# The last quarter of the final down projection, token-major on top of transposed residuals, with row sums on ScalarE, and longer distances in the norm queues

## The diff under test

The last quarter of the last layer's down projection no longer adds into xT. For each block of 128 tokens and each half of 512 features, four transposes put the residual into a PSUM bank and four matmuls with the activations as the stationary side add the down projection on top. ScalarE squares the bank and sums the rows in the same instruction, DVE adds the two sums and epsilon, GpSimd takes the power, and one block later DVE scales out of the bank and the block is stored. The final norm's square, add and row-sum steps are gone, as is `fin_store`. The other norms get 14 steps instead of 12, with four steps instead of two between a pair's sum and its matmul, and three sum buffers; in `hq` there are more empty places around `dia` and `bc`. The first FFN chunk does four hidden blocks for j 0 to 2 before it touches j 3, and its ring and next-weight loads are issued accordingly later. The loads of sgB move ahead of A for j 3, and the transposes `lnt` 0 and 1 of the conv branch each move to an earlier place.

```diff
--- before.py
+++ after.py
@@ -242,10 +242,11 @@
     wsT = alloc("wsT", [128, 4, 128], BF16)
     wpl = alloc("wpl", [128, 2, 128], BF16)
     dF = alloc("dF", [128, 4, 128], F32)
-    sqr = [alloc("sqr%d" % i, [128, NT], BF16) for i in range(2)]
+    sqr = [alloc("sqr%d" % i, [128, NT], BF16) for i in range(3)]
     r1 = alloc("r1", [128, 16], F32)
     r2 = alloc("r2", [128, 16], F32)
-    rF = alloc("rF", [128, 16], F32)
+    rF = alloc("rF", [128, 24], F32)
+    epsc = alloc("epsc", [128, 8], F32)
     bnv = alloc("bnv", [128, 48], F32)
     bna = alloc("bna", [128, 4, 16], F32)
     xT = alloc("xT", [128, 8, S], F32)
@@ -308,7 +309,7 @@
                for j in range(NJ)] for h in range(min(2, nseq))]
     gFB = AT("gFB", 94208, [128, D], F32)
     osA = [AT("osA%d" % i, o, [128, D], F32) for i, o in enumerate((114688, 118784, 122880, 86016, 90112))]
-    osB = [AT("osB%d" % i, o, [128, D], F32) for i, o in enumerate((77824, 81920, 86016, 90112, 104640))]
+    junk = [AT("junk%d" % i, 126976 + 1024 * i, [128, NT], BF16) for i in range(2)]
     osF = [AT("osF%d" % i, 28672 + 4096 * i, [128, D], F32) for i in range(8)]
 
     quads = [nc.alloc_psum_tensor("quad%d" % i, [128, 2048], F32) for i in range(2)]
@@ -572,6 +573,7 @@
     pool(lambda e: e.tensor_copy(out=identb[:], in_=identF[:]), [bC], [bC])
     pool(lambda e: e.memset(onesb[:], 1.0), [], [bC])
     pool(lambda e: e.memset(mhalf[:], -0.5), [], [bC])
+    pool(lambda e: e.memset(epsc[:], RMS_EPS), [], [bC])
     pool(lambda e: e.memset(ocS[:], 1.0 / 1024.0), [], [bC])
     load_w_a(0)
     dma("sync", pv[:], pv_d, [], [bPV])
@@ -617,10 +619,12 @@
                                        base=0, channel_multiplier=-1), [bb_], [bb_])
 
     sq_rr = [0]
+    sm_rr = [0]
 
     def norm_closures(s, l, j, rt, kind, with_xb, xbv=False):
         st = {}
         sqs = {}
+        sms = {}
         br = B("r", kind, j)
 
         def sq(k):
@@ -631,20 +635,25 @@
 
         def add(p):
             a, b = sqs[2 * p], sqs[2 * p + 1]
-            tt(sqr[p % 2][:], sqa[a][:], sqa[b][:], ALU.add, [sqa[a].b(), sqa[b].b()], [B("sqr", p % 2)])
+            i = sm_rr[0] % len(sqr)
+            sm_rr[0] += 1
+            sms[p] = i
+            tt(sqr[i][:], sqa[a][:], sqa[b][:], ALU.add, [sqa[a].b(), sqa[b].b()], [B("sqr", i)])
 
         def stat(p):
             if p == 0:
                 st["bk"], st["bb"] = next_bank()
             bk, bb = st["bk"], st["bb"]
 
-            def fn(e, bk=bk, p=p):
+            i = sms[p]
+
+            def fn(e, bk=bk, p=p, i=i):
                 ins = None
                 for q in range(4):
-                    ins = e.matmul(bk[:, q:q + 1], sqr[p % 2][:, q * 128:(q + 1) * 128], ocS[:, 0:1],
+                    ins = e.matmul(bk[:, q:q + 1], sqr[i][:, q * 128:(q + 1) * 128], ocS[:, 0:1],
                                    start=(p == 0 and q == 0), stop=(p == 3), skip_group_check=True)
                 return ins
-            P.add("tensor", fn, reads=[B("sqr", p % 2), bC], writes=[bb])
+            P.add("tensor", fn, reads=[B("sqr", i), bC], writes=[bb])
 
         def mkxb(k):
             if xbv or k % 2 == 0:
@@ -659,18 +668,18 @@
                                            in1=mhalf[:, 0:4], op=ALU.pow), [br, bC], [br])
 
         def step(i):
-            if i >= 5 and i % 2 == 1:
-                stat((i - 5) // 2)
+            if i >= 7 and i % 2 == 1:
+                stat((i - 7) // 2)
             if i < 8:
                 if with_xb:
                     mkxb(i)
                 sq(i)
             if i >= 3 and i % 2 == 1 and i <= 9:
                 add((i - 3) // 2)
-            if i == 11:
+            if i == 13:
                 fin()
-        for i in range(12):
-            push(lambda i=i: step(i), (kind, s, l, j) if i == 11 else None, nq if kind == "r2" else None)
+        for i in range(14):
+            push(lambda i=i: step(i), (kind, s, l, j) if i == 13 else None, nq if kind == "r2" else None)
 
     def x_tr(s, j):
         xs = xstage[min(s, 1)][j]
@@ -686,29 +695,60 @@
         for k in range(8):
             push(lambda k=k: f(k))
 
-    def fin_store(s, j, stages):
-        br = B("r", "rF", j)
-
-        def f(q, hf):
-            tb = j * 4 + q
+    def last_down(s, ci):
+        nf = CHUNKS[ci][1]
+        wt = wd_t(ci)
+        stages = osA if s + 1 < nseq else osF
+        held = []
+
+        def close():
+            tb, bks = held.pop(0)
             os_ = stages[tb % len(stages)]
-            bk, bb = next_bank()
-            transposes([(bk[:, kk * 128:(kk + 1) * 128],
-                         xT[:, hf * 4 + kk, j * NT + q * 128:j * NT + (q + 1) * 128], identF[:])
-                        for kk in range(4)], [bxT(hf * 4 + kk, j) for kk in range(4)] + [bC], [bb])
-            stt(os_[:, hf * 512:(hf + 1) * 512], bk[:], rF[:, 4 * j + q:4 * j + q + 1],
-                gFB[:, hf * 512:(hf + 1) * 512], ALU.mult, ALU.mult, [bb, br, gFB.b()],
-                [os_.b(hf, lo=2048 * hf, n=2048)])
-            if hf == 1:
-                dma("sync", out_d[s, tb * 128:(tb + 1) * 128, :], os_[:],
-                    [os_.b(0, lo=0, n=2048), os_.b(1, lo=2048, n=2048)], [], final=True)
-        for q in range(4):
+            c = 8 + (tb % 4)
+            for hf, (bk, bb) in enumerate(bks):
+                stt(os_[:, hf * 512:(hf + 1) * 512], bk[:], rF[:, c:c + 1], gFB[:, hf * 512:(hf + 1) * 512],
+                    ALU.mult, ALU.mult, [bb, B("rF", c), gFB.b()], [os_.b(hf, lo=2048 * hf, n=2048)])
+            dma("sync", out_d[s, tb * 128:(tb + 1) * 128, :], os_[:],
+                [os_.b(0, lo=0, n=2048), os_.b(1, lo=2048, n=2048)], [], final=True)
+
+        for tb in range(S // 128):
+            j = tb // 4
+            t0 = slice(tb * 128, (tb + 1) * 128)
+            bks = []
+            c = 8 + (tb % 4)
             for hf in range(2):
-                push(lambda q=q, hf=hf: f(q, hf))
+                bk, bb = next_bank()
+
+                def fn(e, bk=bk, hf=hf, t0=t0):
+                    ins = None
+                    for kk in range(4):
+                        e.matmul(bk[:, kk * 128:(kk + 1) * 128], xT[:, hf * 4 + kk, t0], identF[:], start=(kk == 0),
+                                 stop=False, is_transpose=True, skip_group_check=True)
+                    for fi in range(nf):
+                        ins = e.matmul(bk[:], act[:, fi, t0], wt[:, fi, hf * 512:(hf + 1) * 512], start=False,
+                                       stop=(fi == nf - 1), skip_group_check=True)
+                    return ins
+                P.add("tensor", fn, reads=[bxT(hf * 4 + kk, j) for kk in range(4)] + [act_b(fi, j) for fi in range(nf)] +
+                      [bwd(ci), bC], writes=[bb])
+                a = 2 * (tb % 4) + hf
+                P.add("scalar", lambda e, hf=hf, bk=bk, a=a: e.activation(out=junk[hf][:], in_=bk[:], func=AF.Square,
+                      scale=1.0 / 32.0, accum_out=rF[:, a:a + 1]), reads=[bb], writes=[junk[hf].b(), B("rF", a)])
+                bks.append((bk, bb))
+                if hf == 0 and len(held) > 0:
+                    close()
+                tick(2)
+            a = 2 * (tb % 4)
+            ts(rF[:, c:c + 1], rF[:, a:a + 1], rF[:, a + 1:a + 2], epsc[:, 0:1], ALU.add, ALU.add,
+               [B("rF", a), B("rF", a + 1), bC], [B("rF", c)])
+            pool(lambda e, c=c: e.tensor_tensor(out=rF[:, c:c + 1], in0=rF[:, c:c + 1], in1=mhalf[:, 0:1], op=ALU.pow),
+                 [B("rF", c), bC], [B("rF", c)])
+            held.append((tb, bks))
+            if s + 1 < nseq and tb in (3, 7):
+                pre(s + 1, j)
+        while held:
+            close()
 
     def pre(s, j):
-        if s > 0:
-            fin_store(s - 1, j, osA if j < 2 else osB)
         x_tr(s, j)
         if s > 0 and j < 2:
             push(lambda: x_dma(s, j + 2))
@@ -1038,8 +1078,11 @@
             bk, bb = hold["k"]
             stt(h2T[j][:, k, :], xT[:, k, jc(j)], pvc(l, PV_G2 + k), bk[:], ALU.mult, ALU.mult,
                 [bxT(k, j), bb, bPV], [bh2(j, k)])
-        hq.append((dia, None, ("r2", s, l, j)))
+        hq.append((lambda: None, None, ("r2", s, l, j)))
         hq.append((lambda: None, None, None))
+        hq.append((dia, None, None))
+        for _ in range(3):
+            hq.append((lambda: None, None, None))
         hq.append((bc, None, None))
         for k in range(8):
             hq.append((lambda k=k: sc(k), ("h2", s, l, j) if k == 7 else None, None))
@@ -1049,11 +1092,13 @@
 
     def FFN(s, l, after):
         cnt = [0]
+        uses = {}
         for ci, (f0, nf) in enumerate(CHUNKS):
             last = ci + 1 == len(CHUNKS)
             if ci == 0:
-                order = [(fi, j) for j in range(NJ) for fi in range(2)]
-                order += [(fi, j) for fi in range(2, nf) for j in range(NJ)]
+                order = [(2 * h + fi, j) for h in range(2) for j in range(NJ - 1) for fi in range(2)]
```

(40 more changed lines are left out.)

## The program it belongs to

```
for l in range(2):
    h = rms_norm(x, norm1_g[l])
    z = h @ w_in[l]                       # (B, S, 1792): columns for A, B, C
    ya = conformer_conv(za, ...)          # GLU, causal depthwise conv 31, LayerNorm, silu, w_pw
    yb = spatial_gating(zb, ...)          # gelu, LayerNorm(v), causal 128x128 mixing, u*(W v + b)
    yc = multiscale_pool(zc, ...)         # trailing means 2/4/8/16 minus token, w_pool, scale
    x = x + concat(ya, yb, yc) @ w_out[l]
    h = rms_norm(x, norm2_g[l])
    gate, up = split(h @ w_gate_up[l])    # 1024 -> 2 x 2816
    x = x + (silu(gate) * up) @ w_down[l] # 2816 -> 1024
return rms_norm(x, final_g)               # rms_norm: x * rsqrt(mean(x*x) + 1e-6) * g
```

## Baseline

| | |
|---|---|
| time, median of 3 runs | 2924.85 us (2922.9 to 2927.22) |
| profiled execution, its own time | 2920.39 us |
| its span, slowest core | 2918.8 us (all cores 2903.2 to 2918.8) |
| PE busy | 2770.4 us, 95% of the span |
| DVE / ACT / POOL busy | 1222.0 / 766.0 / 173.6 us |
| chain that ended last | PE 87%, DVE 4%, issue 3%, ACT 2%, DMA 2%, POOL 1% |

### Its profile

One profiled execution on the slowest core, in us unless ns is written; L12 is line 12 of the kernel. 1 busy time (PEld: TensorE's weight loads), 2 busy tenths in 40 slices (PEclk: granted clock), 3 DMA queues, 4 the chain that ended last, 5 costly groups with the idle time before them and its releaser, 6 DMA issues.

```text
span 2918.8 us, 42424 instructions; the slowest of 8 cores (2903.2 to 2918.8 us)
## 1 busy us (share of the span) xinstructions
PE 2770.4 (95%) x14844; PEld 1410.5 (48%) x14844; DVE 1222.0 (42%) x2225; ACT 766.0 (26%) x1316; POOL 173.6 (6%) x274
## 2 busy tenths in 40 slices
PE   6998999999999899999979989999999989999997
PEld 4663444444565344444556634444445644444444
DVE  4645232233563432323655462332344643323236
ACT  4553101102544211010354431011035532010112
POOL 2110100000010100000000001000000100000000
PEclk9999999999999999999999999999999999999999
DMA  9321722200313162111342307212003022221102
GB/s 196 58 49 22 103 44 36 37 15 16 58 29 70 25 93 50 36 31 22 141 122 50 50 2 118 37 30 51 15 2 59 23 50 37 34 46 37 37 15 116
DMA packets 124031, 150.35 MB, mean 52 GB/s; under 512 B 71728, under 2 KB 98224, under 8 KB 121776
## 3 DMA queue, kind: packets, MB, share of 16 engines
q0 software_dynamic: 36512, 97.33, 20.0%
q1 hardware_dynamic: 87312, 50.31, 6.3%
HBM read 215.05 MB, written 25.69 MB: 82 GB/s over the span
## 4 chain that ended last, share of the span: by engine, by line
PE 87%; DVE 4%; issue 3%; ACT 2%; DMA 2%; POOL 1%; SPq 1%; DVEq 0%; ACTq 0%; POOLq 0%
PE quad L345 79%; PE quad L363 3%; PE quad L992 3%; PE quad L822 2%; DVE sqr L384 1%; DVE xT L384 1%; ACT sqa L374 1%; DVE h2T L396 1%; DMA xst<-x 1%; PE quad L816 1%; ACT dF L374 1%; POOL r L658 1%; PE quad L644 1%; SPq L337 1%; DMA sgB<-sg_ln_g 0%
## 5 line engine op out<-in xcount | busy, mean ns | idle before, releaser
L345 PE MATMUL quad<-h2T,ring 128*128 128x512 bf16 x5632 | 1225.1, 380 | 0.0
L345 PEld LDWEIGHTS quad<-h2T,ring 128*128 128x128 bf16 x5632 | 550.9, 98 | 668.2 <-issue 11.4
L384 DVE TENSOR_TENSOR act<-tsil,quad 128x512 bf16<-128x512 f32 x352 | 242.0, 687 | 936.2 <-PE quad L345 928.6
L345 PE MATMUL quad<-act,wd 128*128 128x512 bf16 x2816 | 619.7, 379 | 0.1
L374 ACT ACTIVATE tsil<-quad 128x512 f32<-128x512 f32 x352 | 210.1, 597 | 1478.0 <-PE quad L345 1474.9
L384 DVE TENSOR_TENSOR xT<-xT,quad 128x512 f32<-128x512 f32 x640 | 439.0, 687 | 344.2 <-PE quad L345 314.1
L345 PEld LDWEIGHTS quad<-act,wd 128*128 128x128 bf16 x2816 | 273.0, 98 | 321.2 <-issue 2.4
L374 ACT ACTIVATE sqa<-xT 128x512 bf16<-128x512 f32 x320 | 183.4, 619 | 194.0 <-DVE sqr L384 159.6
L345 PE MATMUL quad<-w_a_sb,xb 128*128 128x384 bf16 x1024 | 182.5, 335 | 0.3 <-issue 0.3
L345 PE MATMUL quad<-w_uv_sb,xb 128*128 128x384 bf16 x1024 | 171.0, 326 | 0.0
L345 PEld LDWEIGHTS quad<-w_a_sb,xb 128*128 128x128 bf16 x1024 | 99.3, 99 | 64.8 <-issue 7.4
(11 more groups left out here) (120 smaller groups left out, 1689.9 us busy)
## 6 DMA issues: line engine op xcount, KB each, us to landing
ring<-w_gate_up POOLq DMA_DIRECT2D x88, 512.0 KB, 7.2
wd<-w_down POOLq DMA_DIRECT2D x12, 1536.0 KB, 11.7
xst<-x SPq DMA_DIRECT2D x24, 512.0 KB, 6.8
out<-osF SPq DMA_DIRECT2D x16, 512.0 KB, 2.7
w_a_sb<-w_a POOLq DMA_DIRECT2D x8, 768.0 KB, 21.8
w_uv_sb<-w_uv POOLq DMA_DIRECT2D x8, 768.0 KB, 34.0
yd<-ytok SPq DMA_DIRECT2D x16, 384.0 KB, 2.6
y<-yd SPq DMA_DIRECT2D x128, 48.0 KB, 2.8
```

What stands on the lines that cost most here:

```text
L345: ins = e.matmul(out, l, r, start=(first and i == 0), stop=(last and i == n - 1))
L384: return P.add(eng, lambda e, out=out, in0=in0, in1=in1, op=op: e.tensor_tensor(out=out, in0=in0, in1=in1, op=op), reads=reads, writes=writes)
```

## Measured

The edit saved 3.5% of the run time.

The kernel after took 2824.11 us, median of 4 runs (2816.4 to 2828.11), against 2926.03 us before: a ratio of 0.9652, 95% interval 0.9625 to 0.9679, about 102 us less. On the two chips that ran the experiments some cores lost far more to the clock than others, in the kernel before too (2923.7 to 3396.8 us), so the experiments are read by the spans of the undisturbed cores in each profiled execution; by the same measure, the median of all cores, the kernel went from 2909.8 to 2815.4 us, 94.4 us less. Part of the distance between 102 and 94 is that the profiled execution of the kernel before, 2920.39 us, was quicker than the 2926.03 us of its timed runs.

The account below looks back on a forecast made before the run. TensorE was taken to bound the kernel, busy for 2770.4 of 2918.8 us. The terms 16 + 10 + 6 + 27 + 14 + 8 - 4 gave 77 us saved, so 2848 us, range 2818 to 2880.

Parts of the forecast that it names:

- The token-major part: Last down projection and final norm: 16 us saved ending sequence 2, 10 in sequence 1, 6 from row-sum matmuls; 32 us.
- The stage at the end of sequence 2: Last down projection to span end: about 65 us before, about 49 after at 1.30 us per bank; 16 saved.
- The stage between the sequences: Same last stage in the first sequence: of 18.2 us of waits for pair sums, 10 saved, ScalarE becoming nearly full.
- the 6 us for the row-sum matmuls: Final norm: the 128 row-sum matmuls that fall away were worth another 6 us.
- The diagonals: TensorE's 35.1 us of waits at 16 broadcasts: one more group of eight matmuls (1.74 us) removes about 27 us.
- Pair sums outside the two end stages: About 30 of the 60.3 us of TensorE waits for pair sums lie there; 14 us counted as saved.
- sgB and the conv transposes: Conv branch: earlier loads of sgB and the moved transposes give perhaps 8 us.
- The later h2T: Norm output h2T for j 2 comes later with the new queues and may cost 4 us back.
- The way to the other side: Last down projection: 3.2 us of chain follow 2.6 us of matmuls in all 32 blocks, adding 102 us; slower 0.04.

## Looking back

### Why the prediction held, and where its sum fell short

The prediction of 2848 us (2818 to 2880), faster with a chance of 0.93, held with 2824.11 us. Its sum was 77 us; the medians show 102, the cores' spans 94.

**The main cause of the gain is that TensorE no longer waits in the norm queues.** With the queue changes alone the median core span fell from 2909.8 to 2840.4 us, 69 of 94 us (73 to 77 against executions of the kernel before on the chip that ran it); with the token-major last quarter alone it fell by 23 us. TensorE's waits, added up on the slowest core, went from 141 to 74 us. The largest single one was for the diagonals of norm 2, 35.1 us before and none after; with only the distance around those diagonals put back the median of cores 0 to 3 was 2861.7 us, where that of all cores after is 2815.4.

**The step that failed: a wait was priced at its own length.** The prediction added idle microseconds and took the clock as given (0.983 on the core it read). But in this kernel many stretches with waits run at a lower mean clock. Before, on that core (start and end, length, then busy time of PE, PEld, DVE, ACT and POOL, granted clock, DMA share, GB/s):

```profile
300.00:700.00 400.00, 400.00 (x1855) 181.35 (x1854) 121.14 (x177) 47.77 (x80) 15.21 (x26) 1.00 0.28 46
1440.00:1480.00 40.00, 30.28 (x208) 18.48 (x208) 23.44 (x48) 21.40 (x38) 3.85 (x4) 0.87 0.33 124
...
2860.00:2890.00 30.00, 24.11 (x168) 14.58 (x166) 25.12 (x45) 8.98 (x16) 2.04 (x2) 1.00 0.32 127
```

Without a wait TensorE is busy for all of 400 us and the clock is 1.00; with 10 us idle in 40 it is 0.87. Not every wait does it: the last stretch has 6 us idle in 30 and 1.00. The mean clock of the cores rose from 0.986 to 0.9916. Counted in full, (1 - 0.986) of 2910 us is 40.7 us lost to the clock and (1 - 0.9916) of 2815 us is 23.6, so some 17 us came from the clock alone; the cores of the kernel after are 2.5 us longer for each 0.001 less of clock, and by that it is 14. With the 67 us of waits that makes 81 to 84 of 94; some 10 are left for work that left TensorE (the 128 row-sum matmuls) and for what no wait names. That the waits drive the clock was tested on the kernel with the old distance around the diagonals: ten matmuls of constants put into each of its 16 waits for them left work and waits together no shorter, raised the clock from 0.988 to 0.991 and took 7 us off the core spans (2861.8 to 2855.1 us). The Trainium skill, TensorE: Matmul & The Clock Gate, section Terms, puts the penalty at the throttled time times one minus the clock ratio, half of the time at the lower level. The cores of the kernel after agree in the main: that rule makes it an estimated 2.8 us for each 0.001 of mean clock, and they show 2.5.

**The token-major part was mis-sized upward: 32 us forecast, 23 measured alone** (23 to 31 against executions of the kernel before on the chip that ran it). The stage at the end of sequence 2 came out as forecast: 1.30 us per bank, about 50 us in all, 15 to 16 saved (65 to 50 with this part alone). The stage between the sequences gave 12 us where 10 were forecast for its waits. But half of the 6 us for the row-sum matmuls was counted twice: the 16 us are a difference of whole stages, and those of sequence 2 were in it. The two stages gave 27 us on the one core; why the median of the cores shows less no run singles out.

**The diagonals: 27 forecast, 35 measured**, because the distance was taken as one more group of matmuls. In the trace of one core two more groups of eight, 3.5 us, lie ahead of the broadcast than with the old distance, as long as the longest of these waits (3.5 us).

**Pair sums outside the two end stages: 14 forecast, about 14 measured.** Of 60.3 us before, 18.2 and 12.1 lay in the end stages and 30 elsewhere; after it is 23.3, of which 7.7 lie between the sequences, so 16 elsewhere.

**sgB and the conv transposes: 8 forecast, about 11 measured, but from one of them only.** The waits for `silT` and `xc`, in and around the moved transposes, went from 18.2 (14.6 and 3.6) to 7.6 us. The earlier loads of sgB gave nothing: the conv's first matmul waited 5.4 to 10.5 us before and 6.5 to 14.6 after, depending on the core, with the releaser named differently. The row had named a load that landed late; the matmul doesn't read sgB at all, but y2 and toep. With the queue changes alone the row names the load of y2 for one of these four waits on seven of the eight cores (0.9 to 3.4 us). What holds up the others stays open.

**The later h2T: 4 forecast, 8.8 measured**, in four waits ahead of j 2, one in each layer of each sequence. It is the price of the longer queue, and it is small only because the first FFN chunk now reads j 3 last: with the old order four waits of some 6 us ahead of j 3 came on top, 33.9 us in 8, and the median span of cores 0 to 3 rose by 40 us.

**That the terms add up so well is in part luck.** The terms as measured, 27 (both stages, on one core) + 35 + 14 + 11 - 9, make 78 us against the 77 forecast: a token-major part that gave less and an h2T that cost more are made up for by diagonals and transposes that gave more. The clock is what the sum lacks, and with it the time came out 24 us below the forecast.

**The way to the other side did not come.** In it the chain of square, sum, power and scalings set the pace of every block, for about 2950 us. In sequence 2 a bank followed another every 1.30 us with the chain beside it, and TensorE was busy for all of the 41.5 us between 2765.5 and 2807 us on one core.

### What to carry to other kernels

On an engine that is busy for 95% of the span, list its waits by who ends them, and give each small chain (sum, power, diagonal, broadcast) as many independent matmul groups of distance as it is long; then see who reads the end of the longer queue first, and let it read later. Price a wait of TensorE at more than its length when the granted clock of that stretch is below 1.00. A row that names the last releaser is no proof that moving this releaser helps: check what else the instruction needs.

### What the runs showed of the hardware

- Waits of TensorE of 3.5 us at most (16 of them for the diagonals, 39.9 us in all on one core) went with a granted clock of 0.95 and 0.96 in two stretches of 100 us in which four of them lie; with matmuls of constants in them it stayed at 1.00, and the kernel was 7 us faster for doing useless work.
- Float32 transposes and bf16 matmuls that add onto them in one bank, four and four, ran at 1.30 us per bank with the clock at 1.00 and no wait, for 41.5 us on one core.
- A square with row sums on ScalarE is two instructions: 0.60 us for 128x512 out of PSUM, and 0.20 us to read the sum. The power on GpSimd took 0.54 us for 128x1, and 1.04 us for the 128x4 of the other norms.
